# Differential attention on eight cores: one map to a PSUM bank, the two maps of a pair summed before the turn

### What does this kernel compute?

```python
h = h + hybrid_mixer(rms_norm(h))      # 8 forgetting heads beside 8 differential heads
h = h + peer(rms_norm(h))              # product keys, 8 heads, top 16 of 16384 experts
h = h + sigmoid(rms_norm(h) @ w_gate) * (p @ w_ple)

# a differential head (64 wide, two halves of 32, each half normalised)
def smap(q, k):
    l = q @ k.T * diff_scale + bias    # bias of the head, by distance
    return softmax(where(chunk_causal, l, NEG_INF))
a = smap(qd1, kd1) - lam * smap(qd2, kd2)
o_d = rms_norm(a @ vd, diff_sub_gain) * (1 - lambda_init)
```

### What does the change do?

The halves of the differential query and key weights are put in another order on the host, so that a score bank now holds one map of both heads (rows 0 to 63 the even head, 64 to 127 the odd one). VectorE scales map 2 by -lambda/sum and then, in one instruction, scales map 1 by 1/sum and adds map 2. The sum is turned once a pair, at chunk 3 of the unit after, and copied whole by ScalarE, which does it two rounds of its loop behind. VectorE's order becomes: maxima, norm of the next keys, their low rows, then scaling and sum. The bias is held per pair and row half, so its tile is half as large.

```diff
+        w_f_parts = sb("w_f_parts", [P, CHUNKS, P], F32R)
         mask_at = at[0]
-        w_f_parts = sb_at("w_f_parts", [P, CHUNKS, P], bias_at, mask_at, F32R)
+        rel_bias = sb_at("rel_bias", [P, PAIRS, NEAR], bias_at, mask_at)
...
-        SCORE_AT, TURN_AT = 1, 6
+        SCORE_AT, TURN_AT = 1, 3
...
+                    runs = bass.AP(rel_rows.tensor, half * REL_COLS, [[1, OWN], [2 * REL_COLS, PAIRS], [1, NEAR]])
...
+                        pairs = rel_bias[:, 2 * (n - 2):2 * (n - 1), :]
+                        nc.gpsimd.tensor_tensor(pairs, pairs, d_mask[:, FAR:].unsqueeze(1).to_broadcast([P, 2, NEAR]),
...
-                def turn_weights(n, g=0):
-
-                    s = score_of(n, g)
-                    if s:
-                        pe.wait_ge(pT_ready, s)
+                def turn_weights(n):
+
+                    if n:
+                        pe.wait_ge(pT_ready, n)
                     else:
                         pe.wait_ge(v_out, TILES)
-                    pe.wait_ge(diag_ready, s + 1)
+                    pe.wait_ge(diag_ready, n + 1)
                     for i in range(TILES):
                         t = nc.tensor.transpose(banks[:, PT_BANK, i * P:(i + 1) * P],
-                                                p_sb[:, s % P_RING, i * P:(i + 1) * P], ident)
+                                                p_sb[:, score_of(n) % P_RING, i * P:(i + 1) * P], ident)
                     t.then_inc(pT_done, 1)
...
-                    after(u + 2, TURN_AT, turn_weights, n, 0)
-                    after(u + 3, 0, turn_weights, n, 1)
-                after(VD_UNIT + 2, 2, diff_values, 0)
-                after(VD_UNIT + 2, 6, diff_values, 1)
+                    after(u + 3, TURN_AT, turn_weights, n)
+                after(VD_UNIT + 2, 6, diff_values, 0)
+                after(VD_UNIT + 2, 7, diff_values, 1)
...
-                def first_maps_out(n, g):
-
-                    act.wait_ge(pT_done, score_of(n, g) + 1)
+                def diff_weights_out(n):
+
+                    act.wait_ge(pT_done, n + 1)
                     act.wait_ge(o_done, n - PAIRS + 1)
-                    nc.scalar.copy(pT[:, n % PAIRS, :, g * OWN:(g + 1) * OWN],
-                                   turned_maps()[:, :, 0, :]).then_inc(pT_first, 1)
+                    nc.scalar.copy(pT[:, n % PAIRS].rearrange("p i t -> p (i t)"),
+                                   banks[:, PT_BANK, :]).then_inc(pT_ready, 1)
...
-                    if n > PAIRS:
-                        first_maps_out(n - 1, 0)
                     if PAIRS <= n < 2 * PAIRS:
                         key_high_rows(n)
-                    if n > PAIRS:
-                        first_maps_out(n - 1, 1)
+                    if n > PAIRS + 1:
+                        diff_weights_out(n - 2)
+                diff_weights_out(2 * PAIRS - 1)
...
-                        dve.wait_ge(pT_done, s - P_RING + 1)
+                        dve.wait_ge(pT_done, pair_of(s - P_RING) + 1)
...
-                def weight_diag(n, g):
-
-                    s = score_of(n, g)
-                    if s == PAIRS:
+                def scale_weights(n):
+
+                    s = score_of(n)
+                    map1 = p_sb[:, s % P_RING, :]
+                    if n < PAIRS:
+                        dve.wait_ge(p_ready, s + 1)
+                        nc.vector.reciprocal(inv[:, s:s + 1], total[:, s:s + 1]).then_inc(t_inv, 1)
+                        dve.wait_ge(t_inv, n + 1)
+                        nc.vector.tensor_scalar(map1, map1, inv[:, s:s + 1], None, ALU.mult).then_inc(diag_ready, 1)
+                        return
+                    if n == PAIRS:
                         dve.wait_ge(lam_step, 6)
-                    dve.wait_ge(p_ready, s + 1)
-                    nc.vector.reciprocal(inv[:, s:s + 1], total[:, s:s + 1]).then_inc(t_inv, 1)
-                    dve.wait_ge(t_inv, s + 1)
-                    if n < PAIRS:
-                        nc.vector.tensor_scalar(p_sb[:, s % P_RING, :], p_sb[:, s % P_RING, :], inv[:, s:s + 1], None,
-                                                ALU.mult).then_inc(diag_ready, 1)
-                        return
-                    nc.vector.tensor_scalar(p_sb[:, s % P_RING, :], p_sb[:, s % P_RING, :], inv[:, s:s + 1], sign[:],
-                                            ALU.mult, ALU.mult).then_inc(diag_ready, 1)
-
-                def weights_out(n, g=0):
-                    dve.wait_ge(pT_done, score_of(n, g) + 1)
-                    if n < PAIRS:
-                        nc.vector.tensor_copy(pT[:, n % PAIRS].rearrange("p i t -> p (i t)"),
-                                              banks[:, PT_BANK, :]).then_inc(pT_ready, 1)
-                        return
-                    dve.wait_ge(pT_first, 2 * (n - PAIRS) + g + 1)
-                    both = pT[:, n % PAIRS, :, g * OWN:(g + 1) * OWN]
-                    nc.vector.tensor_tensor(both, both, turned_maps()[:, :, 1, :], ALU.add).then_inc(pT_ready, 1)
+                    map2 = p_sb[:, (s + 1) % P_RING, :]
+                    dve.wait_ge(p_ready, s + 2)
+                    nc.vector.reciprocal(inv[:, s:s + 2], total[:, s:s + 2]).then_inc(t_inv, 1)
+                    dve.wait_ge(t_inv, n + 1)
+                    nc.vector.tensor_scalar(map2, map2, inv[:, s + 1:s + 2], sign[:], ALU.mult,
+                                            ALU.mult).then_inc(map2_scaled, 1)
+                    dve.wait_ge(map2_scaled, n - PAIRS + 1)
+                    nc.vector.scalar_tensor_tensor(out=map1, in0=map1, scalar=inv[:, s:s + 1], in1=map2, op0=ALU.mult,
+                                                   op1=ALU.add).then_inc(diag_ready, 1)
+
+                def fox_weights_out(n):
+                    dve.wait_ge(pT_done, n + 1)
+                    nc.vector.tensor_copy(pT[:, n % PAIRS].rearrange("p i t -> p (i t)"),
+                                          banks[:, PT_BANK, :]).then_inc(pT_ready, 1)
...
                 for n in range(PAIRS, 2 * PAIRS + 1):
-                    if 1 <= n <= 2 * PAIRS:
-                        for g in range(tiles_of(n - 1)):
-                            score_max(n - 1, g)
-                        for g in range(tiles_of(n - 1)):
-                            weight_diag(n - 1, g)
+                    for a in range(tiles_of(n - 1)):
+                        score_max(n - 1, a)
+                    if n == PAIRS:
+                        scale_weights(n - 1)
                     if n < 2 * PAIRS:
                         key_norm(n)
-                    if 1 <= n <= 2 * PAIRS:
-                        if n == 2 * PAIRS:
-                            value_out(TILES, VD_UNIT)
-                        weights_out(n - 1)
-                    if PAIRS <= n < 2 * PAIRS:
+                    if n == PAIRS:
+                        fox_weights_out(n - 1)
+                    if n < 2 * PAIRS:
                         key_low_rows(n)
                     if n > PAIRS:
-                        weights_out(n - 1, 1)
-                    if n == PAIRS:
+                        scale_weights(n - 1)
+                    else:
                         fox_out()
-                for t in range(1, TILES):
+                for t in range(TILES):
                     value_out(TILES + t, VD_UNIT + t)
...
+    def by_maps(v):
+
+        return v.reshape(D, PAIRS, 2, 2, HALF).swapaxes(2, 3).reshape(D, FOX_WIDTH)
+
+    qd, kd = by_maps(qd), by_maps(kd)
...
```

More of the change, by code:

```diff
@@ L169, in layer @@
         bias_at = at[0]
-        rel_bias = sb("rel_bias", [P, HEADS, NEAR])
+        w_f_parts = sb("w_f_parts", [P, CHUNKS, P], F32R)
         mask_at = at[0]
-        w_f_parts = sb_at("w_f_parts", [P, CHUNKS, P], bias_at, mask_at, F32R)
+        rel_bias = sb_at("rel_bias", [P, PAIRS, NEAR], bias_at, mask_at)
         f_mask = sb("f_mask", [P, SEQ])
@@ L295, in layer @@
         p_ready, t_inv, diag_ready = sem("p_ready"), sem("t_inv"), sem("diag_ready")
+        map2_scaled = sem("map2_scaled")
         q_half_T, sc_half = sem("q_half_T"), sem("sc_half")
         pT_done, pT_ready, o_done, o_out = sem("pT_done"), sem("pT_ready"), sem("o_done"), sem("o_out")
-        pT_first = sem("pT_first")
         sub_sq, sub_ms, sub_ln, sub_ri, sub_done = (sem("sub_sq"), sem("sub_ms"), sem("sub_ln"), sem("sub_ri"),
@@ L337, in layer, with score_of, pair_of @@
         SMALL_LOADS = 8
-        def score_of(n, g=0):
-            return n if n < PAIRS else PAIRS + 2 * (n - PAIRS) + g
+        def score_of(n, a=0):
+            return n if n < PAIRS else PAIRS + 2 * (n - PAIRS) + a
+        def pair_of(s):
+            return s if s < PAIRS else PAIRS + (s - PAIRS) // 2
         def proj_bank(u):
@@ L363, in low_made @@
                 engine.wait_ge(lo_made, b - K_BLOCK + 1)
-        def turned_maps():
-            return banks[:, PT_BANK, :].rearrange("p (i a t) -> p i a t", i=TILES, a=2)
         def slot_free(engine, b):
@@ L432, in _ @@
```

(103 more changed lines are left out.)

### Where does the old version spend its time?

How to read it: one execution, slowest core, us unless ns; L and a number is a source line. 1 busy time by engine, 2 the same in 40 slices (tenths; PEclk the granted TensorE clock), 3 DMA queues, 4 the chain that set the end, 5 groups by cost and what they waited for, 6 DMA issues and landing times.

```text
span 373.7 us, 4984 instructions; the slowest of 8 cores (370.5 to 373.7 us)
## 1 busy us (share of the span) xinstructions
PE 252.1 (67%) x1850; PEld 139.2 (37%) x1850; DVE 210.0 (56%) x559; ACT 110.2 (29%) x244; POOL 120.6 (32%) x104
## 2 busy tenths in 40 slices
PE   7999899999989999796571555315334333334665
PEld 5787557777767775363110111001001000001222
DVE  2534935564887602565988844696454444444452
ACT  4552544675776201203412111121014000000023
POOL 4003372663661000146183443306234334340000
PEclk9999999999999999997555555555555555555869
DMA  7999986976109598999999999999999999999950
GB/s 165 279 287 310 361 237 189 295 266 213 56 2 321 180 288 284 313 328 307 330 331 351 335 341 344 341 341 334 326 322 346 337 342 344 343 344 341 322 182 30
DMA packets 20503, 105.62 MB, mean 283 GB/s; under 512 B 2752, under 2 KB 4328, under 8 KB 11776
## 3 DMA queue, kind: packets, MB, share of 16 engines
q0 software_dynamic: 9360, 67.11, 52.9%
q1 hardware_dynamic: 11120, 38.20, 32.9%
HBM read 105.03 MB, written 0.27 MB: 282 GB/s over the span
## 4 chain that ended last, share of the span: by engine, by line
DMA 50%; PE 32%; DVE 7%; issue 5%; POOL 2%; ACT 2%; SPq 1%; DVEq 0%; POOLq 0%; ACTq 0%
DMA turned_ring<-in_experts,idx 23%; DMA query_ring<-in_experts,idx 19%; PE banks L825 7%; DMA w_raw<-in_w_blocks 7%; PE banks L644 3%; PE banks L646 3%; PE banks L645 3%; PE banks L990 2%; PE banks L650 2%; PE banks L660 2%; PE banks L652 2%; PE banks L651 2%; DMA x_raw<-in_x_t 2%; PE banks L727 1%; DVE p_sb L1491 1%
## 5 line engine op out<-in xcount | busy, mean ns | idle before, releaser
L554 POOL DMA_INDIRECT first_ring<-in_experts,idx x30 | 36.0, 1199 | 90.4 <-PE banks L990 44.9
L990 PE MATMUL banks<-first_ring,spread 128*32 128x256 f32 x240 | 31.5, 617 | 44.5 <-DVE spread L1726 44.4
L1716 DVE CUSTOM_DVE_ANT_0 first_ring<-x_dup,first_ring 128x1024 f32<-128x1024 f32 x30 | 36.6, 1222 | 26.9 <-DMA first_ring<-in_experts,idx 26.9
L1205 ACT ACTIVATE act_z<-z 128x1 f32<-128x1 f32 x64 | 12.8, 203 | 131.7 <-DVE z L1716 131.6
L990 PE MATMUL banks<-turned_ring,spread 128*32 128x256 f32 x192 | 25.3, 624 | 30.9 <-DVE spread L1726 30.9
L1716 DVE CUSTOM_DVE_ANT_0 turned_ring<-x_dup,turned_ring 128x1024 f32<-128x1024 f32 x24 | 29.4, 1223 | 25.8 <-DMA turned_ring<-in_experts,idx 25.8
L554 POOL DMA_INDIRECT turned_ring<-in_experts,idx x23 | 24.2, 1054 | 30.8 <-PE banks L990 22.2
L990 PEld LDWEIGHTS banks<-first_ring,spread 128*32 128x32 f32 x240 | 5.9, 138 | 68.2 <-DVE spread L1726 67.5
L513 POOL TENSOR_TENSOR w_lo<-w_raw,w_hi 128x1024 fp32r<-128x1024 f32 x11 | 27.0, 2461 | 7.6 <-ACT w_hi L1009 7.6
L990 PE MATMUL banks<-query_ring,spread 128*32 128x256 f32 x80 | 10.8, 634 | 27.2 <-DVE spread L1726 27.2
L644 PE MATMUL banks<-nT_hi,w_hi 128*128 128x512 f32 x64 | 26.9, 420 | 2.3 <-POOL w_lo L513 1.7
(11 more groups left out here) (243 smaller groups left out, 517.4 us busy)
## 6 DMA issues: line engine op xcount, KB each, us to landing
w_raw<-in_w_blocks SPq DMA_DIRECT2D x15, 512.0 KB, 9.6
wq_sb<-in_w_q SPq DMA_DIRECT2D x4, 1024.0 KB, 15.0
w_o<-in_w_out SPq DMA_DIRECT2D x4, 1024.0 KB, 10.5
w_query<-in_w_query SPq DMA_DIRECT2D x2, 2048.0 KB, 10.4
w_query_late<-in_w_query SPq DMA_DIRECT2D x2, 2048.0 KB, 13.9
x_sb<-in_x SPq DMA_DIRECT2D x4, 512.0 KB, 12.9
x_raw<-in_x_t SPq DMA_DIRECT2D x3, 512.0 KB, 10.3
w_g_first<-in_w_gate SPq DMA_DIRECT2D x1, 1536.0 KB, 9.8
```

What stands on the lines that cost most here:

```text
L554: nc.gpsimd.indirect_dma_start(out=gathered_rows(j, 0, 2 * D), out_offset=None, in_=experts, in_offset=bass.IndirectOffsetOnAxis(ap=idx[:, ...
L990: t = nc.tensor.matmul(banks[quarter(r), Y_BANKS[j // GROUP_PICKS], 0:QUARTER_D], spread[:, j % 2, :], gathered_rows(j, D + r * QUARTER_D, ...
L1205: nc.scalar.activation(act_z[:, j:j + 1], z[:, j:j + 1], ACT.Gelu).then_inc(act_ready, 1)
L1716: nc.vector.tensor_tensor_reduce(out=rows_in, in0=x_dup[j // GROUP_PICKS][:], in1=rows_in, scale=1.0, scalar=0.0, op0=ALU.mult, op1=ALU.ad ...
```

### How long did it take before?

| | |
|---|---|
| time before, median of 3 runs | 377.05 us (375.56 to 390.61) |
| the profiled execution, its own time | 375.49 us |
| its span, slowest core | 373.7 us (cores: 370.5 to 373.7) |
| busy: PE, DVE, ACT, POOL | 252.1, 210.0, 110.2, 120.6 us |
| chain that ended last, shares | DMA 50%, PE 32%, DVE 7%, issue 5%, POOL 2%, ACT 2% |
| DMA, 112 to 121 us / from 150 us to 350 us | 321 / about 305 to 350 GB/s |
| differential pairs, first to last scores | 94.2 to 122.2 us |
| first differential value unit to the last projection | 109.4 to 140.9 us |

### Did it help?

The kernel needs nearly the same time, 0.32% less.

The changed kernel takes 375.23 us (median of 23 runs), the kernel before 377.19 us (median of 23 runs). The ratio is 0.9968 with a 95% interval of 0.9953 to 0.9984: about 1.2 us (0.6 to 1.8) less. The medians count every execution, and the ratio only those in which no die ran at a lower granted clock, so it is not the ratio of the medians.

What follows compares the result with a forecast made beforehand. The prediction took TensorE, busy nearly all the time from 94 to 130 us, as the bound. Removed transposes 1.8, stalls 1.4 and score waits 0.3 sum to 3.5 us, taking 377.05 to 373.5 us, range 371.0 to 376.6.

Steps and rivals of the forecast that it cites:

- TensorE is the bound, so the removed turns count in full, 1.8 us: On TensorE, between 94 and 130 us: four of eight groups of four transposes go, 0.44 us each, saving 1.8 us.
- Scaling and sum behind the low rows leave the path, 1.4 us of stalls and 0.3 more go: On the path of the next keys: both TensorE stalls at turns vanish, 1.4 us, plus an estimated 0.3 us around the scores.
- The added instruction and the copy have slack until the turn, a unit later: One longer VectorE instruction a pair and one full ScalarE copy were claimed to have slack until the turn a unit later.
- ScalarE's work and waits sum to 8.6 us a round, which the head start of a unit absorbs: In rounds with two high parts: ScalarE about 8.6 us against TensorE's 7.8, absorbed by a unit's head start.
- The gain is passed on whole to the end: After 176 us, gathers set the pace; they start earlier but run no faster, so the whole 3.5 us reaches the end.

### Why was the prediction wrong in size?

The direction was right and 375.2 us lies within 371.0 to 376.6, but 3.5 us were forecast and about 1.2 (0.6 to 1.8) were measured. Of that miss 1.6 us lie between the scores of the first and those of the last differential pair, three rounds of the pipeline, a round being the time from one pair's scores to the next pair's. They took 26.97 us before and 25.09 after, 1.9 us less; by the forecast it would have been 23.5. The rest, 0.7 us, is about the half-width of the measured interval.

**The main cause.** The gain is small because the differential pairs are paced by a loop through VectorE and ScalarE and no longer by TensorE, and the scaling and the sum of the maps still stand in that loop, ahead of the next pair's maxima. In the third round of the changed kernel the loop is: maxima 1.95 us, second exponential 0.75, logarithm and exponential of the key norm 1.28, norm 0.73, first high rows 0.65, low rows 1.44, and from 110.89 to 112.34 us reciprocal, scaling and sum, 1.45; together 8.25 us, the round's length. In the second round, 9.16 us, the sum took 0.91 us more than in the third (1.66 for 0.75), while a GpSimd instruction that had started first was running. With the two instructions cut to an eighth of their columns the three rounds fell from 25.09 to 23.99 us and the kernel from 0.9968 to 0.9919 of the time before: that is 1.1 of the 1.6 us that the rounds fell short of the forecast, and the third round was then at 7.84 us paced by TensorE. With one more scaling of map 2 the rounds grew by 3.87 us and the kernel to 1.0055.

**"TensorE is the bound, so the removed turns count in full, 1.8 us": wrong.** TensorE was busy for 25.3 of 26.9 us before, which looked like a bound, but the loop beside it was as long. With the new layout and the single turn, but VectorE's old order, the rounds took 27.14 us against 26.97 before: TensorE waited in the freed time, 1.07 and 1.74 us at two of the scores. With each turn of the changed kernel done twice the rounds took 25.11 instead of 25.09 us. That kernel has four turns within the three rounds, where the kernel before had six and the changed one two, so it does not test whether all four removed ones would hide.

**"Scaling and sum behind the low rows leave the path, 1.4 us of stalls and 0.3 more go": half right.** They left the path to the low rows, and with the new layout in place this order made the whole gain: the rounds took 27.14 us with the scaling ahead of the keys and 25.09 with it behind, 2.05 us. Whether the order alone, in the old layout with six turns, would have given as much was not tried. The stalls at the turns vanished. But new waits stand at the scores, 0.57 us and thrice some 0.4.

**"The added instruction and the copy have slack until the turn, a unit later": the step that failed most.** The slack was read from who uses the result. What mattered was what follows on the same engine: VectorE's next work was the maxima, and these are the start of the loop. The 0.55 us of the scaling and the 0.75 us of the sum, 1.66 where GpSimd was in its way, went straight into the round; the forecast had put them at nothing.

**"ScalarE's work and waits sum to 8.6 us a round, which the head start of a unit absorbs": wrong as a picture.** The work of ScalarE and of VectorE was summed by engine; the right sum goes through both in turn, and gives 8.25 us of which no head start takes anything, as each pair's exponentials stand ahead of the next keys' norm.

**"The gain is passed on whole to the end": right as far as it can be resolved.** I compare the change up to the issue of the query weights, which the end of the projections releases, with the change of the measured time (ratio times 377 us). In order, for the changed kernel, the scaling and sum cut to 64 columns, map 2 scaled twice, each turn done twice, the scaling ahead of the keys, and GpSimd held back until after the sum, they are: -1.8 and -1.2; -2.9 and -3.1; +2.1 and +2.1; -0.9 and -1.2; +0.3 and +0.9; -2.0 and -2.0 us. The first number of each pair lies within the interval of the second, the changed kernel's own at its very edge (-1.8, interval -1.8 to -0.6), so that a loss of some tenths behind the projections remains possible there; no run tested it.

### What carries over to other kernels?

An engine that is busy for 94% of a stretch need not be its pace: follow one item of the pipeline from engine to engine until it meets the same instruction of the next item, and sum that loop. Moving work behind the thing that needs it early helps only until the next instruction of that engine that is in the loop; ask of moved work what stands behind it in its own queue, not when its result is used. And work on VectorE that stands in the loop costs more than its own duration where GpSimd is busy.

### What did the runs show of the hardware?

VectorE's instructions that read and write SBUF alone waited for GpSimd's to end, whatever their own length: a sum of 64 columns took 1.20 us beside a GpSimd instruction of 1.31 us that had started 0.19 us earlier, and 0.28 us without it; of 512 columns 1.66 and 0.75; a scaling with one input 2.62 and 0.55. The maxima, which read one input from PSUM, kept their 0.48 us throughout. Where VectorE was first it was GpSimd that took longer, 1.84 instead of 1.29 us. The Trainium skill, "SBUF — State Buffer", section "Who interferes with whom", says that a VectorE instruction with two SBUF inputs contends with a GpSimd instruction that reads SBUF, and one in a two-port mode with GpSimd, and that whoever issues first has the shared ports for the whole instruction while the other blocks. The traces agree, with the numbers just given; in which mode the scaling with one input ran they don't show. What had not been expected is that such a wait is hard to move away: with GpSimd delayed by about 1.2 us the sum was free, and 0.75 us of waiting came back at the low rows.

TensorE's granted clock fell to its lower level among the pairs only in the two kernels in which it waited longest there: on 3 of 8 cores with the scaling ahead of the keys (waits up to 1.8 us) and on 1 of 8 with map 2 scaled twice (2.5 us). In the other five kernels, with waits up to 1.1 us, it fell on none of 40 cores. In one case it cost the round 1.3 us, with matmuls 0.43 us apart instead of 0.23. Cores with the same waits kept their clock, so why one fell and another didn't stays open.
